# First mixer: the rotary pair swap moved from TensorE to VectorE, and four places where the order on the engines changes

**Trace summary.** One profiled execution on the slowest core, in us unless ns is written; L12 is line 12 of the kernel. 1 busy time (PEld: TensorE's weight loads), 2 busy tenths in 40 slices (PEclk: granted clock), 3 DMA queues, 4 the chain that ended last, 5 costly groups with the idle time before them and its releaser, 6 DMA issues.

```text
span 1958.9 us, 21827 instructions
## 1 busy us (share of the span) xinstructions
PE 1891.2 (97%) x8620; PEld 1532.1 (78%) x8620; DVE 1220.4 (62%) x1750; ACT 797.5 (41%) x1286; POOL 0.2 (0%) x4
## 2 busy tenths in 40 slices
PE   8999899999999999988799999999999899999999
PEld 6766789788888888755588888888788688888887
DVE  5566666577777444635477777533988667777521
ACT  4137410454444333234454444323755554444311
POOL 0000000000000000000000000000000000000000
PEclk9999999999999999997899999999999999999999
DMA  6211110232222233210032232223111032222222
GB/s 225 86 54 65 49 28 1 64 120 97 97 97 95 90 96 117 92 32 17 28 124 97 97 98 94 100 93 101 54 44 54 11 108 97 97 97 97 94 95 80
DMA packets 48918, 160.69 MB, mean 82 GB/s; under 512 B 5552, under 2 KB 6192, under 8 KB 48688
## 3 DMA queue, kind: packets, MB, share of 16 engines
q1 hardware_dynamic: 48816, 159.29, 24.6%
HBM read 157.17 MB, written 2.10 MB: 81 GB/s over the span
## 4 chain that ended last, share of the span: by engine, by line
PE 90%; ACT 5%; DVE 4%; issue 1%; DMA 0%; DVEq 0%; SPq 0%; ACTq 0%
PE bank L156 89%; ACT mixer_arena L625 2%; ACT wh L625 1%; DVE mixer_arena L1040 1%; DVE mixer_arena L1048 1%; DVE even_arena L1534 1%; DVE wl L1040 1%; ACT even_arena L625 0%; PE bank L516 0%; DVE even_arena L1044 0%; ACT L625 0%; DVE even_arena L1048 0%; ACT conf_diag_l L625 0%; ACT conf_diag_h L625 0%; ACT sq L625 0%
## 5 line engine op out<-in xcount | busy, mean ns | idle before, releaser
L625 ACT ACTIVATE wh<-raw 128x1024 fp32r<-128x1024 f32 (+2 forms) x310 | 308.9, 999 | 790.0 <-PE bank L156 777.1
L156 PE MATMUL bank<-nh,wh 128*128 128x512 f32 x1520 | 602.4, 396 | 11.4 <-DVE nl L1048 8.2
L156 PE MATMUL bank<-nh,wl 128*128 128x512 f32 x1520 | 593.2, 390 | 0.0
L156 PE MATMUL bank<-nl,wh 128*128 128x512 f32 x1520 | 592.9, 390 | 0.0
L1040 DVE TENSOR_TENSOR wl<-raw,wh 128x1024 fp32r<-128x1024 f32 (+2 forms) x310 | 355.7, 1148 | 287.3 <-ACT wh L625 286.5
L156 PEld LDWEIGHTS bank<-nh,wh 128*128 128x128 f32 x1520 | 286.2, 188 | 76.6 <-DVE wl L1040 8.5
L156 PEld LDWEIGHTS bank<-nl,wh 128*128 128x128 f32 x1520 | 286.2, 188 | 63.3 <-issue 4.3
L156 PEld LDWEIGHTS bank<-nh,wl 128*128 128x128 f32 x1520 | 286.0, 188 | 60.3
L156 PE MATMUL bank<-ff_yh,wh 128*128 128x512 f32 x528 | 205.4, 389 | 0.0
L156 PE MATMUL bank<-ff_yl,wh 128*128 128x512 f32 x528 | 205.4, 389 | 0.0
L156 PE MATMUL bank<-ff_yh,wl 128*128 128x512 f32 x528 | 205.4, 389 | 0.0
(11 more groups left out here) (191 smaller groups left out, 1802.5 us busy)
## 6 DMA issues: line engine op xcount, KB each, us to landing
raw<-in_ff_a_up SPq DMA_DIRECT2D x44, 512.0 KB, 3.3
raw<-in_ff_b_up SPq DMA_DIRECT2D x44, 512.0 KB, 3.2
raw<-in_ff_c_up SPq DMA_DIRECT2D x44, 512.0 KB, 3.2
raw<-in_w_in SPq DMA_DIRECT2D x32, 512.0 KB, 3.3
raw<-in_pw SPq DMA_DIRECT2D x24, 512.0 KB, 3.3
raw<-in_even_in SPq DMA_DIRECT2D x16, 512.0 KB, 3.3
raw<-in_ff_a_down_a SPq DMA_DIRECT2D x8, 512.0 KB, 3.2
raw<-in_ff_a_down_b SPq DMA_DIRECT2D x8, 512.0 KB, 3.2
```

The costliest lines, as they stand in the source:

```text
L156: return e.matmul(out, lhsT, rhs, start=start, stop=stop, skip_group_check=True)
L625: return e.activation(out, in_, func, **kw).then_inc(n.give(sem), 1)
```

**Starting point.**

| what | value |
|---|---|
| median of 3 runs | 1962.77 us (1962.27 to 1963.08) |
| the profiled execution | 1960.69 us, span 1958.9 us |
| TensorE (PE) busy over the span | 1891.2 us, 97% |
| VectorE (DVE), ScalarE (ACT) busy | 62%, 41% |
| chain that ended last | PE 90%, ACT 5%, DVE 4% |
| matmul starts inside a piece, full clock | 0.23 us apart (75.88, 76.11, 76.34) |
| granted TensorE clock, 40 to 90 us | 1.00 of full |
| granted TensorE clock, 90 to 98 us and 213 to 225 us | 0.79 and 0.72 |
| VectorE busy, 40 to 67 us and 67 to 90 us | 17.82 of 27.00, 12.64 of 23.00 us |
| a rotary step's VectorE operation, 128 x 512 f32 | 0.68 to 0.69 us |
| `head_scale` of 4 heads on VectorE | 2.49 us |
| TensorE's work on a block of 128 tokens in the gates stage | first 219.14 to 223.98 us, second 229.54 to 232.12 us |
| ScalarE, 209.00 to 212.82 us | table load 1.28, three `silu` 1.67, `wh` 1.04 us |

**Task.**

```python
n = _rms_norm(h, attn_norm_w[l])
proj = jnp.einsum('bsd,dc->bsc', n, w_in[l])
(gq, gk, gv, gg, ga, gb, rq, rk, rv, rg) = jnp.split(proj, split_idx, axis=-1)

def _rotate_every_two(x):
    x1 = x[..., ::2]
    x2 = x[..., 1::2]
    return jnp.stack((-x2, x1), axis=-1).reshape(x.shape)

def _xpos_rotary(x, pos):
    ...
    return x * jnp.cos(phase)[:, None, :] + _rotate_every_two(x) * jnp.sin(phase)[:, None, :]

q = _xpos_rotary(q.astype(jnp.float32).reshape(bsz, s, h, d), pos)
k = _xpos_rotary(k.astype(jnp.float32).reshape(bsz, s, h, d), pos) * (d ** -0.5)
...
q = _l2norm(q.reshape(bsz, s, h, d)) * (d ** -0.5)   # the delta network's heads
k = _l2norm(k.reshape(bsz, s, h, d))
```

**Change tried.**

- The swap is a `stream_shuffle` on VectorE (neighbouring partitions change places); the signs go into the `sin` table. The eight float32 products, their matrix and the semaphore `swap_done` are gone. `rope(4)` stands behind the gates' first product.
- The first key piece of the delta network goes to bank 6 instead of bank 0, and bank 6 is vacated before the transposes that use it.
- VectorE takes the four banks of values out before the last `feed()` of their stage, not behind it.
- At the first piece of gates VectorE scales eight heads before its `feed()`, and ScalarE does its `feed()` before three `silu`, not behind them.

```diff
--- before.py
+++ after.py
@@ -106,7 +106,7 @@
  nh_ready sq_ready nl_ready acc_done stat_done root_done rcol_done rcol_ready wfe_ready
  sqb_ready accb_done second_sum both_roots
  tap_done conv_done silu_done glu_done ah_ready al_ready
- ea_ready gates_for_act gates_logged swap_done rope_done
+ ea_ready gates_for_act gates_logged rope_done
  ret_scored ret_weighed ret_done ret_copied decay_rows gcols_done gcols_ready spread spread_taken spread_used dec_ready decayed
  gdn_tap gdn_conv gdn_silu head_squared head_summed head_logged head_root head_scaled
  chunk_ready chunk_used first_T flipped first_U rg_silu gg_silu ret_mix ret_hi ret_low
@@ -248,13 +248,6 @@
         piece(j, yh, yl, range(HEADS), ready=ready, base=base)
 
 
-    def swap(s):
-        e.wait_ge(c.evac, s + 1)
-        if s >= 2:
-            e.wait_ge(c.rope_done, s - 1)
-        x = (m1.rq if s < HEADS else m1.rk)[:, s % HEADS, :]
-        mm(bank[4 + s % 2][:, :], m1.rotate, x, True, True).then_inc(n.give(c.swap_done), 1)
-
     take(0)
     take(1)
     first_pair()
@@ -267,14 +260,10 @@
         if s == 3:
             e.wait_ge(c.root_done, 1)
             root_columns(6)
-            e.wait_ge(c.mix_ready, 16 * 3)
-        if s >= 3:
-            swap(s - 3)
     take(0)
     piece(0, c.nh, c.nl, range(DK))
-    swap(5)
-    swap(6)
-    token_pieces(between={0: (7,)}, fn=swap)
+    e.wait_ge(c.mix_ready, 16 * 2)
+    token_pieces()
 
 
     steps = [(h, j) for h in range(HEADS) for j in range(TB)]
@@ -302,8 +291,9 @@
         mm(bank[m1.sum_bank[i % 6]][:, :], c.ones[:, :], m1.hsq[i], True, True).then_inc(n.give(c.head_summed), 1)
 
     for i in range(12):
-        take(i % 2)
-        piece(i % 2, c.nh, c.nl, range(DK))
+        j = i % 2 if i else 6
+        take(j)
+        piece(j, c.nh, c.nl, range(DK))
         if 1 <= i <= 8:
             ret_output(2 * i - 2)
             ret_output(2 * i - 1)
@@ -315,6 +305,7 @@
             ret_scores(2 * i)
             ret_scores(2 * i + 1)
         if i == 1:
+            vacate(6)
             e.wait_ge(c.decay_rows, 1)
             for t in range(TB):
                 done = e.transpose(bank[6][:, t * 64:(t + 1) * 64], m1.rows[0:64, t * P:(t + 1) * P], c.ident[0:64, 0:64])
@@ -803,13 +794,15 @@
 
     roots_of(6, 2, 1.0 / P)
     roots_of(8, 4, 1.0)
+    feed()
     for q in (9, 10, 11):
         silu(q)
 
 
     for i in range(9):
         if i < 8:
-            feed()
+            if i:
+                feed()
             group()
         if i < HEADS:
             act(c.sq[:, i % 2, :], c.sq[:, i % 2, :], ACT.Silu, c.rg_silu)
@@ -1155,9 +1148,11 @@
     def rope(s):
         x = (m1.rq if s < HEADS else m1.rk)[:, s % HEADS, :]
         e.wait_ge(c.evac, s + 1)
+        settle()
+        e.stream_shuffle(m1.ropes[2 + s % 2], x, [i ^ 1 for i in range(32)]).then_inc(n.give(c.vec_step), 1)
         tt(m1.ropes[s % 2], x, m1.cos, ALU.mult, c.vec_step)
-        e.wait_ge(c.swap_done, s + 1)
-        tt(m1.ropes[2 + s % 2], bank[4 + s % 2][:, :], m1.sin, ALU.mult, c.vec_step)
+        settle()
+        tt(m1.ropes[2 + s % 2], m1.ropes[2 + s % 2], m1.sin, ALU.mult, c.vec_step)
         settle()
         tt(x, m1.ropes[s % 2], m1.ropes[2 + s % 2], ALU.add, c.rope_done)
 
@@ -1168,14 +1163,14 @@
         scaled((m1.rq if s < HEADS else m1.rk)[:, s % HEADS, :], s % 4)
         feed()
         if s == 4:
-            e.wait_ge(c.mix_ready, 16 * 3)
+            e.wait_ge(c.mix_ready, 16 * 2)
         if s >= 4:
             rope(s - 4)
-    rope(4)
     z, az, ln = m1.z[0:64, :], m1.az[0:64, :], m1.ln[0:64, :]
     arrive()
     tt(z, bank[0][0:64, :], c.r[0:64, :], ALU.mult, c.evac)
     feed()
+    rope(4)
     e.wait_ge(c.cols_rest, 16)
     settle()
     ts(z, z, col(c, "ab_bias", parts=64), ALU.add, c.vec_step)
@@ -1187,14 +1182,15 @@
     rope(6)
     for w in range(RING):
         arrive()
+        if w == RING - 1:
+            e.wait_ge(c.rcol_ready, 1)
+            for t in range(TB):
+                ts(m1.rv[:, t, :], bank[t][:, :], c.rcol[:, t:t + 1], ALU.mult, c.evac)
         feed()
         if w == 0:
             rope(7)
             settle()
             clear(m1.rows[0:64, :])
-    e.wait_ge(c.rcol_ready, 1)
-    for t in range(TB):
-        ts(m1.rv[:, t, :], bank[t][:, :], c.rcol[:, t:t + 1], ALU.mult, c.evac)
 
 
     steps = [(h, j) for h in range(HEADS) for j in range(TB)]
@@ -1245,7 +1241,7 @@
         arrive()
         if i >= 3:
             e.wait_ge(c.gdn_conv, i - 2)
-        scaled(m1.pad[:, i % 3, TAPS_GDN - 1:TAPS_GDN - 1 + S], i % 2)
+        scaled(m1.pad[:, i % 3, TAPS_GDN - 1:TAPS_GDN - 1 + S], i % 2 if i else 6)
         feed()
         if i == 0:
             e.wait_ge(c.gates_logged, 1)
@@ -1323,11 +1319,11 @@
                 scaled(c.sq[:, i % 2, :], i % 2)
             else:
                 scaled(m1.gg[:, i - HEADS, :], i % 2)
+            if i == 0:
+                for q in range(4, 12):
+                    head_scale(q)
+                settle()
             feed()
-        if i == 0:
-            for q in range(4, 12):
-                head_scale(q)
-            settle()
         if 1 <= i <= TB:
             e.wait_ge(c.rg_silu, i)
             if i == 1:
@@ -1729,7 +1725,6 @@
     for s in range(3, NPIECES):
         if s == 4:
             load(m1.tables, d["tables"], c.mix_ready)
-            load(m1.rotate, d["rotate"], c.mix_ready)
             load(m1.select, d["select"], c.mix_ready)
         if s == 6:
             load(m1.masks, d["masks"], c.mask_ready)
@@ -1783,7 +1778,7 @@
             masks=A[:, 39 * S - 2 * P:39 * S], above=A[:, 39 * S - 2 * P:39 * S - P], below=A[:, 39 * S - P:39 * S],
             qd=slots(A, 39, 4), M=slots(A, 43, 4), qk=slots(A, 47, 4),
             tables=A[:, 43 * S:45 * S], cos=slots(A, 43), sin=slots(A, 44), z=slots(A, 45), az=slots(A, 46), ln=slots(A, 47),
-            rotate=A[:, 49 * S:49 * S + P], select=slots(A, 42),
+            select=slots(A, 42),
             rows=slots(A, 22), d=c.sq[:, 0, :].rearrange("p (t s) -> p t s", s=P),
             hsq=[slots(A, i) for i in (19, 20, 21, 22, 16, 17, 4, 5, 12, 13, 14, 15)], sum_bank=(6, 7, 2, 3, 4, 5),
             oret=slots(A, 0, 4), kbg=slots(A, 4, 4), kd=slots(A, 8, 4), vb=slots(A, 12, 4), gg=slots(A, 0, 4),
@@ -1855,10 +1850,6 @@
 def shape_constants():
     i = np.arange(P)
     out = dict(consts=np.concatenate([np.ones((P, P)), np.eye(P)], 1))
-    rotate = np.zeros((P, P))
-    rotate[i[1::2], i[0::2]] = -1.0
-    rotate[i[0::2], i[1::2]] = 1.0
-    out["rotate"] = rotate
     out["select"] = np.concatenate([np.repeat((i == h)[:, None] * 1.0, P, 1) for h in range(HEADS)], 1)
     out["even_select"] = np.concatenate([np.repeat((i == h)[:, None] * 1.0, P, 1) for h in range(AH)], 1)
     out["causal"] = np.where(i[None, :] <= i[:, None], 0.0, NEG)
@@ -1874,7 +1865,7 @@
     out["levels"] = np.concatenate(levels + [np.zeros((P, 2 * S - LEVELS * P))], 1)
     angle = 1.0 / (10000.0 ** np.linspace(0.0, 1.0, P // 2, dtype=np.float32).astype(np.float64))
     phase = (np.arange(S, dtype=np.float32)[None, :] * np.repeat(angle, 2).astype(np.float32)[:, None]).astype(np.float64)
-    out["tables"] = np.concatenate([np.cos(phase), np.sin(phase)], 1)
+    out["tables"] = np.concatenate([np.cos(phase), np.where(i % 2, 1.0, -1.0)[:, None] * np.sin(phase)], 1)
     rel = np.arange(S)[None, :] - i[:, None]
     out["decay"] = np.concatenate([np.where(rel >= 0, np.exp(rel * np.log(1.0 - 2.0 ** (-5.0 - h))), 0.0) * P ** -0.5
                                    for h in range(HEADS)], 1)
```

**Outcome.** New time over old: 0.989, so faster.

| | before | after |
|---|---|---|
| median, 4 runs each | 1962.52 us (1961.03 to 1963.08) | 1940.38 us (1940.21 to 1941.67) |
| ratio, 95% interval | | 0.989 (0.9874 to 0.9905) |
| profiled execution, span | 1960.69 us, 1958.9 us | 1940.36 us, 1938.6 us |
| TensorE busy, matmul records | 1891.2 us, 8620 | 1881.1 us, 8604 |
| VectorE busy | 1220.4 us | 1226.8 us |

The kernel became 22.1 us faster by the medians and 20.3 us by the two traces.

A forecast was written before the change was run, and what follows sets the result against it. TensorE was taken to bound the kernel; swaps 6.7, values 4.9 and head scalings 7.8 us sum to 19.4 us, so 1943.4. Predicted 1943.5 us, range 1939.5 to 1949.

The forecast's parts named there:

- The rotary swap on TensorE: First mixer: eight swap products leave TensorE, 0.86 us each, the first a little less; 6.7 us gained.
- The cost of the shuffle: Eight shuffles on VectorE in exchange for the swaps, estimated at 0.7 to 1.2 us each from its other 128 x 512 operations.
- nothing of this should reach TensorE: VectorE's eight shuffles fit its idle time, 9 of 27 us then 10 of 23 us, so TensorE never waits for them.
- The slack of four banks: Four banks and a ring of four were to keep VectorE's shuffles from delaying TensorE.
- The seam between the retention's values and the delta network's first key piece: TensorE's 3.2 us wait for bank 0 and 1.7 us of slow matmuls go with bank 6 free; 4.9 us.
- The head scalings: With scalings first, 5.5 us of TensorE's 5.76 us wait go, plus 2.3 us of lower clock behind; 7.8 us.
- The way to a slower kernel: Shuffle some 7 us each uses up VectorE's idle time; ropes and evacuations stop TensorE; near 1970 us; chance of slower 0.03.
- the retention's scores: Place where, above all, some of the gain may come back as TensorE's waits for VectorE; no size given.

**Why the prediction was right, and where it was off.**

The main cause of the 22.1 us is that TensorE, which sets the kernel's end, lost 18.9 us of occupation, idle time and low clock in the first mixer: 6.0 us by the rotary swap's move to VectorE, 5.1 by the values' bank and order, and 7.8 by scaling the heads first, each measured in the stretch that it acts on with that part changed alone. (In two of those traces the clock also fell in a stretch between, which none of the three parts changes; in the kernel after it did not.) The prediction said 19.4 us for it, in three terms.

- The rotary swap on TensorE was to be worth 6.7 us (eight float32 products at 0.86 us each, one cheaper), with the shuffles hidden in VectorE's idle time. The kernel with the swap moved alone gained 6.0 us from the token sum to the delta network's first key piece, and 6.8 us by its median. The cost of the shuffle was as estimated: 736 ns beside 687 for a product of two tiles. The Trainium skill, "VectorE: DVE Perf Modes", in its perf-mode tier table, puts the shuffle and a float32 `tensor_tensor` in the same lowest tier; the trace agrees: 736 and 687 ns are 7% apart.
- The step that failed is "nothing of this should reach TensorE". The swaps had also been cover: two of them stood between the last product of the gates' columns and the first of the values, both in bank 0. Without them TensorE waits 0.87 us for VectorE to empty the bank, which takes 0.68 us; VectorE was idle when that work came, so its new load is not the reason. The slack of four banks, on which the prediction counted, was there for pieces that rotate through them (no other wait grew with the swap moved alone) and not for this pair. With the gates' columns in bank 4 the wait was gone and the stretch from the token sum to the first key piece fell from 57.6 to 56.5 us.
- The seam between the retention's values and the delta network's first key piece was to be worth 4.9 us: a wait of 3.2 us for bank 0, and 1.7 us in which twelve matmuls ran at the lower clock after it. With this part changed alone TensorE reached the key piece 3.4 us sooner, and that piece, up to the first retention scores, took 5.4 us instead of 7.2: 5.1 us together, 4.6 by the median. The new bank and the earlier evacuation were not tried one by one.
- The head scalings were to be worth 5.5 us of wait and 2.3 us of low clock. With VectorE's order alone changed the first transposes came 5.5 us earlier and the stage behind them took 47.3 us instead of 49.6: 7.8 us, as said. The prediction ascribed the old wait to scalings that stood behind a high part that ScalarE made late. That was the mechanism, but ScalarE's own reordering was not needed: with it left out the wait ahead of the transposes was 0.25 us, the same as with it. ScalarE's reordering without VectorE's was not run.
- The measured time, 1940.4 us, is 3.1 us below the 1943.5 forecast, near the lower end of the range. That is not the mixer's doing, which gave 0.5 us less than the sum. Two gains that the prediction does not have lie elsewhere, and 0.3 us more are that the median of the kernel before is 1962.5 us in the result and was 1962.8 us when the prediction was made. The second block's attention, untouched, took 1.4 us less (81.9 instead of 83.3 us). It took 81.2 us with the swap and the values together and no change at the heads, and 83.0 us again when 18 products that nothing reads, put into the first feed-forward part, pushed everything behind them 15.5 us back; why it depends on when it begins, if it does, is open. The other 1.8 us are the difference between executions: the traced execution of before (1960.69 us) lies under its median, that of after (1940.36 us) at it.
- The way to a slower kernel, a shuffle of 7 us, did not come about: it took 0.74 us. Nor did the retention's scores take time back: their waits are 5.5 us before and after.

**What to carry to other kernels.**

An operation that is taken off the bounding engine was also time in which others finished: look for the pair of instructions that it stood between, and whether they share a buffer. Where a queue runs several pieces ahead, refilling it can stand behind work that someone waits for at once; put the awaited work first, and the engine that prepares the refill may need no change, as here. An idle gap of TensorE is to be priced with the slow matmuls behind it: here 3.2 us brought 1.7 more and 5.8 us brought 2.3 more, by the rows behind each gap, while a gap of 2.4 us brought something in some executions and nothing in others.

**What the runs showed of the hardware.**

- The same wait may or may not bring the clock down. The kernel after and the one with 18 products that nothing reads added at 445 us are the same instructions until then; behind the same wait (2.36 and 2.34 us) the granted clock stayed at 1.00 from 164 to 172 us in one and was 0.79 in the other, which put the next stage 1.1 us later. With the swap moved alone it fell twice in that stage (to 0.79 and to 0.85 in windows of 8 us), which cost 2.3 us, and with the gates' columns in bank 4 once, 1.6 us: more than the 1.1 us which the free bank was worth. The Trainium skill, "TensorE: Matmul & The Clock Gate", Part 1, says that the number of slow matmuls varies from run to run of one kernel, since the chip's watch over activity runs freely. These traces agree on the variation, 0.79 against 1.00 for the same work; its cause no run here shows.
- One kernel, before, ran between 1960.7 and 1967.1 us in 13 executions on one chip. Differences of a microsecond between such kernels can be read from stages of the traces, not from a few medians.
- A stage with many short waits, the attention, took 81.2 to 83.3 us for the same instructions, and the longer values are those of the four kernels in which it began latest.
